# Four attention stages: the product of values of the head two back, moved between a head's first and second logits

## The chip, the cores and the metric

The kernel runs on one core of one Trainium2 chip. The metric is device time in microseconds (us) of one execution. TensorE is called PE in the views of the profile (PEld is its loading of weights), VectorE is DVE, ScalarE is ACT, GpSimd is POOL and SyncE is SP.

## What is computed

The program runs two small networks one after the other on a sequence of 512 tokens with 1024 features: four layers of the first (forgetting attention, a state-space mixer, a pooling mixer, forgetting attention again, each followed by a gated feed-forward), then two layers of the second (latent attention beside a state-space mixer, then a feed-forward). The change touches only the attention. Of the reference, cut:

```
def forgetting_attention(h, w_in, b_f, w_out):       # 16 heads of 64
    q, k, v, f_logit = split(h @ w_in)
    c = cumsum(log_sigmoid(f_logit + b_f))
    # in blocks of 128 queries:
    logits = q_b @ k.T * 64 ** -0.5 + c_b[:, None] - c[None, :]
    p = softmax(where(key <= query, logits, -inf))
    out = p @ v
    return out @ w_out

def causal_attention(q, k, v):                       # 8 heads, 96 wide keys, 64 wide values
    p = softmax(where(key <= query, q @ k.T * scale, min))
    return p @ v
```

## The kernel before

Every stage is written once per engine, as a list of instructions in a fixed order with explicit semaphore waits; no scheduler moves anything. `FoxAttention` (L1561) is the forgetting attention; `LatentAttention` (L1819) inherits its lists and replaces the logits, the values and the output tiles. Each runs twice.

A head s has four blocks of 128 queries, t = 0 to 3. Block t sees (t+1)*128 keys, so its logits are 128 x 128 up to 128 x 512. For each block:

- `logits(s, t)` on PE: products of queries and keys into one of two PSUM banks, 2 + t % 2, and a matmul with `futureb` that adds the causal mask. It waits (`exp_ready`) until the exponential of two blocks before has emptied its bank; the first block of a head also waits (`qk_low`, `gate_ready`) for the head's staged queries and keys. The forgetting stages use `L1619` to `L1621`, the latent stages `L1859` and `L1860`.
- the maximum of each row on DVE (`L1785`), the exponential with its row sums on ACT (`L1731`), the reciprocal of the sums on DVE (`L1770`), the scaling on POOL (`L1753`, signal `p_scaled`).
- `turn(s, t)` on PE (`L1630`): the t+1 square pieces of the scaled block are transposed into PSUM banks 4 to 6. When head s is turned (`p_turned`), ACT copies bank 5 to SBUF (`L1721`), and DVE copies banks 4 and 6 (`L1717`). Each copy counts `pt_ready` up by one.
- `times_v(s)` on PE (`L1642`): four matmuls, eight in the trace, multiply the turned probabilities of head s by its values into bank 7. It waits until `pt_ready` has all three copies of head s, and in an even head until the output of the pair before has been taken (`o_taken`, DVE `L1774`).

PE works on three heads at once: at head s it makes logits of s, turns s-1 and multiplies s-2. The copies of head s-2 stand in the lists of ACT and DVE behind the exponential and the maximum of block 0 of head s. `turn(s-1, 0)` waits for the same copies as `times_v(s-2)`, because it writes over the banks that they read.

In the forgetting stages PE also projects queries and keys of the next pair of heads between these steps (`project`, `L1302` to `L1304`): 12 matmuls of 128 x 512 behind block 2 and behind block 3 of an even head, 12 behind block 1 and 12 behind block 2 of an odd one. When the projection of a pair is done, ACT stages its high halves (`L1686` to `L1688`) and DVE its low halves (`L1696`, `L1698`), for the even head of the pair at block 2 of the odd head before. ACT and DVE also split the weights of the projection that follows (`L1257`, `L1264`), at block 1 of an odd head. The latent stages have no projection, no staging, and their weights' split only for the stage behind.

Of the kernel before, what the change touches and what calls it, by code (L numbers as in the profile page):

```python
# [320 lines left out]
class Stage:  # L321
# [10 lines left out]
    def tensor(self, e): pass  # L332
# [1228 lines left out]
class FoxAttention(Split):  # L1561
# [83 lines left out]
    def tensor(self, e):  # L1645
        self.project(e, 0, range(DK))
        for s in range(self.heads):
            p, even = s // 2 + 1, s % 2 == 0
            self.logits(e, s, 0)
            self.logits(e, s, 1)  # L1650
            self.project(e, p, () if even else (4, 5))
            if s:
                self.turn(e, s - 1, 0)
                self.turn(e, s - 1, 1)
            if s >= 2:
                self.times_v(e, s - 2)
            self.logits(e, s, 2)
            self.project(e, p, (0, 1) if even else (6, 7))
            if s:
                self.turn(e, s - 1, 2)  # L1660
            self.logits(e, s, 3)
            self.project(e, p, (2, 3) if even else ())
            if s:
                self.turn(e, s - 1, 3)
        for t in range(ST):
            self.turn(e, self.heads - 1, t)
        self.times_v(e, self.heads - 2)
        self.times_v(e, self.heads - 1)
# [1157 lines left out]
```

## Time and profile before

| | |
|---|---|
| time, three runs | median 4139.97 us, 4135.67 to 4144.59 |
| the profiled execution | 4140.44 us, span 4138.6 us |
| mean granted clock of PE | 0.953 |
| PE busy | 3785.0 us, 91% of the span |
| DVE, ACT, POOL busy | 2042.6, 1054.5 and 1074.4 us |

The rows of the trace below come from four views. The table of stretches gives for each stretch its length and the busy time of the engines in it. The view of waits tells which instructions of an engine stood idle, until which instruction of another one, how long in total, how often, and the longest. A timeline lists one engine's instructions by start, with equal neighbours merged, and in brackets the idle time before one and what ended it. Matmuls are pipelined: the end of one is modelled, and the next can start before it. The granted clock is the share of PE's full clock of 2.4 GHz that it was given; the trace has it at 1 or at one half.

The forgetting stages lie at 97 to 318 us and 2000 to 2212 us of the span, the latent stages at 2901 to 2971 and 3630 to 3705 us.

### The profile page before, as it was taken

The numbers are of one execution on the slowest core, as the hardware profiler recorded it, in microseconds if no ns is written. First come the engines' busy times: TensorE is split into PE (matmuls) and PEld (weight loads), VectorE is DVE, ScalarE is ACT, GpSimd is POOL, SyncE is SP. The second block draws the span as 40 slices with busy tenths as digits, with TensorE's granted clock in tenths as the row PEclk, the third lists the DMA queues.
The fourth block names the chain that finished last, engine by engine and source line by source line (L and its number), as shares of the span: only waits on it lengthen the run. The fifth ranks groups of instructions, "written<-read, shape, count | busy, mean of one in ns | idle before, by whom it ended". The sixth has DMA issues, their size and how long they took to land. (4 is left out here: it accounts for less than half of the span.)

```text
span 4138.6 us, 43842 instructions
## 1 busy us (share of the span) xinstructions
PE 3785.0 (91%) x16590; PEld 2848.2 (69%) x16590; DVE 2042.6 (49%) x2614; ACT 1054.5 (25%) x1444; POOL 1074.4 (26%) x835
## 2 busy tenths in 40 slices
PE   6889999958999979999888999897799999879999
PEld 5656888534488857887666888673478877347887
DVE  4446545664354566454445545565453355445334
ACT  2442222111121112222442212232321223232121
POOL 0343634321063506360242636001300000130000
PEclk9999999978999999999999999997899999889999
DMA  3113443210244425443111544220123322002332
GB/s 103 41 31 100 137 130 109 83 46 21 82 138 125 124 60 147 122 126 93 52 41 55 146 119 123 65 61 21 31 81 96 99 76 64 21 21 82 91 107 76
DMA packets 542972, 346.03 MB, mean 84 GB/s; under 512 B 32166, under 2 KB 522028, under 8 KB 542828
## 3 DMA queue, kind: packets, MB, share of 16 engines
q1 hardware_dynamic: 529004, 293.79, 25.0%
q0 software_dynamic: 13824, 50.34, 4.2%
q8 instruction: 88, 1.44, 0.1%
q14 instruction: 56, 0.46, 0.0%
HBM read 341.01 MB, written 3.08 MB: 83 GB/s over the span
## 5 line engine op out<-in xcount | busy, mean ns | idle before, releaser
L1302 PE MATMUL ps<-h_hi,w_hi 128*128 128x512 f32 x2880 | 1140.0, 396 | 37.7 <-DVE h_lo L1223 13.6
L1303 PE MATMUL ps<-h_lo,w_hi 128*128 128x512 f32 x2880 | 1124.2, 390 | 0.0
L1304 PE MATMUL ps<-h_hi,w_lo 128*128 128x512 f32 x2880 | 1124.1, 390 | 0.0
L1264 DVE TENSOR_TENSOR w_lo<-w,w_hi 128x2048 fp32r<-128x2048 f32 (+2 forms) x286 | 647.5, 2265 | 165.2 <-ACT w_hi L1257 163.4
L1257 ACT ACTIVATE w_hi<-w 128x2048 fp32r<-128x2048 f32 (+2 forms) x286 | 492.0, 1721 | 698.1 <-PE ps L1304 638.3
L1302 PEld LDWEIGHTS ps<-h_hi,w_hi 128*128 128x128 f32 x2880 | 543.3, 189 | 156.0 <-issue 39.4
L1304 PEld LDWEIGHTS ps<-h_hi,w_lo 128*128 128x128 f32 x2880 | 542.2, 188 | 114.6
L1303 PEld LDWEIGHTS ps<-h_lo,w_hi 128*128 128x128 f32 x2880 | 543.1, 189 | 108.0 <-issue 0.5
L1393 DVE TENSOR_TENSOR sg<-sg,ps 128x512 f32<-128x512 f32 x132 | 90.9, 689 | 720.5 <-ACT sg L1378 720.5
L1302 PE MATMUL ps<-a_hi,w_hi 128*128 128x512 f32 x1056 | 411.7, 390 | 0.0
L1304 PE MATMUL ps<-a_hi,w_lo 128*128 128x512 f32 x1056 | 410.9, 389 | 0.0
L1303 PE MATMUL ps<-a_lo,w_hi 128*128 128x512 f32 x1056 | 410.8, 389 | 0.0
L1378 ACT ACTIVATE sg<-ps 128x512 f32<-128x512 f32 x132 | 79.0, 598 | 1098.8 <-PE ps L1304 1098.7
L1175 POOL TENSOR_TENSOR w<-w,cact 128x1024 f32<-128x1024 f32 x96 | 184.9, 1926 | 448.6 <-PE ps L1361 448.3
L1177 POOL TENSOR_TENSOR w<-w 128x512 f32<-128x512 f32 x192 | 241.7, 1259 | 15.0
L1304 PEld LDWEIGHTS ps<-a_hi,w_lo 128*128 128x128 f32 x1056 | 198.2, 188 | 41.6
L1302 PEld LDWEIGHTS ps<-a_hi,w_hi 128*128 128x128 f32 x1056 | 198.3, 188 | 40.9
L1303 PEld LDWEIGHTS ps<-a_lo,w_hi 128*128 128x128 f32 x1056 | 198.3, 188 | 40.7
L1178 POOL TENSOR_TENSOR w<-w 128x128 f32<-128x128 f32 x96 | 196.7, 2049 | 7.5
L1753 POOL TENSOR_SCALAR misc<-misc,small 128x128 f32<-128x128 f32 (+3 forms) x128 | 138.2, 1086 | 202.8 <-DVE small L1770 202.5
L1166 POOL DMA_DIRECT2D w<-in_w_ada x96 | 88.8, 925 | 382.1 <-POOLq L2724 316.7
L1785 DVE TENSOR_REDUCE small<-ps 128x1 f32<-128x128 f32 x192 | 93.3, 487 | 187.4 <-PE ps L1621 119.6
(430 smaller groups left out, 4019.1 us busy)
## 6 DMA issues: line engine op xcount, KB each, us to landing
w<-in_ffn_w_gate_up SPq DMA_DIRECT2D x176, 512.0 KB
w<-in_w_ada POOLq DMA_DIRECT2D x96, 512.0 KB, 7.0
w<-in_ffn_w_down SPq DMA_DIRECT2D x64, 704.0 KB
w<-in_w_gate_up SPq DMA_DIRECT2D x88, 512.0 KB
w<-in_w_down SPq DMA_DIRECT2D x32, 704.0 KB
w<-in_fox_w_in SPq DMA_DIRECT2D x32, 512.0 KB
w<-in_w_in SPq DMA_DIRECT2D x14, 1024.0 KB
w<-in_fox_w_in SPq DMA_DIRECT2D x8, 1024.0 KB
```

The source lines that it names most:

```text
L1166: nc.gpsimd.dma_start(three(m.ada_w[:, u % 2, :]), self.source(u)).then_inc(m.sem["ada_in"], 16)
L1175: m.pool(e, tt(three(p), three(m.ada_w[:, u % 2, :]), c, ALU.mult))
L1177: m.pool(e, tt(p[:, 0:n], p[:, 0:n], p[:, n:2 * n], ALU.add))
L1178: tt(p[:, 0:P], p[:, 0:P], p[:, P:2 * P], ALU.add).then_inc(m.sem["ada_summed"], 1)
L1257: last = nc.scalar.activation(hi, raw, ACT.Copy)
L1264: last = nc.vector.tensor_tensor(lo, raw, hi.bitcast(F32), ALU.subtract)
L1302: nc.tensor.matmul(out, hi, a[0][:, k, :], start=k == 0, stop=False)
L1303: nc.tensor.matmul(out, hi, a[1][:, k, :], start=False, stop=False)
L1304: return nc.tensor.matmul(out, lo, a[0][:, k, :], start=False, stop=k == kt - 1)
L1393: m.dve(e, nc.vector.tensor_tensor(t, m.sg[:, par(j), 0, :], m.ps[:, par(j) * 2 + 1, :], ALU.mult))
L1753: nc.gpsimd.tensor_scalar(self.pb[s % 2][t], self.pb[s % 2][t], self.stat(self.ri, s, t), None, ALU.mult).then_inc(m.sem["p_scaled"], 1)
L1785: nc.vector.tensor_reduce(self.stat(self.nm, s, t), m.ps[:, 2 + t % 2, 0:(t + 1) * P], AX.X, ALU.max, negate=True).then_inc(m.sem["max_rea ...
```

## The change

In PE's list for a head, the call of `times_v(s-2)` moves from behind `turn(s-1, 1)` to a place between `logits(s, 0)` and `logits(s, 1)`. `FoxAttention.tensor` serves all four attention stages, so it moves in all of them. The other engines' lists stay as they are.

```
             self.logits(e, s, 0)
+            if s >= 2:
+                self.times_v(e, s - 2)
             self.logits(e, s, 1)
             self.project(e, p, () if even else (4, 5))
             if s:
                 self.turn(e, s - 1, 0)
                 self.turn(e, s - 1, 1)
-            if s >= 2:
-                self.times_v(e, s - 2)
             self.logits(e, s, 2)
```

In an odd head of a forgetting stage (here s = 3; `qk_63` holds its staged queries and keys, `sg` the turned probabilities) PE's list went, before:

```order
L1619 MATMUL ps<-qk_63 128x128 [waits exp_ready,gate_ready,qk_low]
L1620 MATMUL ps<-qk_63 128x128
L1621 MATMUL ps<-futureb,identb 128x128
L1619 MATMUL ps<-qk_63 128x256 [waits exp_ready]
L1620 MATMUL ps<-qk_63 128x256
L1621 MATMUL ps<-futureb,identb 128x128
L1302 MATMUL ps<-h_hi,w_hi_56 128x512
...
L1630 MATMUL ps<-consts,misc 128x128 [waits pt_ready,p_scaled]
L1630 MATMUL ps<-consts,misc 128x128 [waits p_scaled]
L1630 MATMUL ps<-consts,misc 128x128
L1642 MATMUL ps<-sg,act 64x512 [waits pt_ready]
```

And with the change, from the same first logits:

```order
L1621 MATMUL ps<-futureb,identb 128x128
L1642 MATMUL ps<-sg,act 64x512 [waits pt_ready]
L1642 MATMUL ps<-sg,act 64x384
L1642 MATMUL ps<-sg,act 64x256
L1642 MATMUL ps<-sg,act 64x128
L1619 MATMUL ps<-qk_63 128x256 [waits exp_ready]
L1620 MATMUL ps<-qk_63 128x256
L1621 MATMUL ps<-futureb,identb 128x128
L1302 MATMUL ps<-h_hi,w_hi_56 128x512
```

The four products, with their wait for the copies, have moved ahead of the second logits (three matmuls), the twelve matmuls of the projection and the three transposes of the two turns.

In an even head there is no projection between. With the change, from the first logits of head 2 (`qk_62`), PE's list goes:

```order
L1621 MATMUL ps<-futureb,identb 128x128
L1642 MATMUL ps<-misc,act 64x512 [waits pt_ready]
L1642 MATMUL ps<-sg,act 64x384
L1642 MATMUL ps<-sg,act 64x256
L1642 MATMUL ps<-sg,act 64x128
L1619 MATMUL ps<-qk_62 128x256 [waits exp_ready]
L1620 MATMUL ps<-qk_62 128x256
L1621 MATMUL ps<-futureb,identb 128x128
L1630 MATMUL ps<-consts,misc 128x128 [waits pt_ready,p_scaled]
```

The products have moved ahead of the second logits and the two turns, which stood before them.

In a latent head (`arena` holds queries, keys, probabilities and values; the lines with + are where the products stand now):

```order
 L1859 MATMUL ps<-arena 128x128 [waits exp_ready]
 L1860 MATMUL ps<-futureb,identb 128x128
+L1642 MATMUL ps<-arena 64x512 [waits pt_ready]
+L1642 MATMUL ps<-arena 64x384
+L1642 MATMUL ps<-arena 64x256
+L1642 MATMUL ps<-arena 64x128
 L1859 MATMUL ps<-arena 128x256 [waits exp_ready]
 L1860 MATMUL ps<-futureb,identb 128x128
```

They stood behind the two turns that follow the second logits here, as in the other stages.

## Rows read from the trace of the kernel before

**Rows 1.** Stretches: length, busy PE PEld DVE ACT POOL, PEclk, DMA; two pairs, two latent heads.

```profile
164.27:189.23 24.96, 22.24 (x108) 15.69 (x108) 11.87 (x27) 11.07 (x25) 11.08 (x12) 1.00 0.16 43
189.23:215.87 26.64, 23.92 (x109) 16.17 (x109) 11.89 (x27) 11.07 (x25) 11.08 (x12) 0.94 0.15 40
3662.89:3670.68 7.79, 6.45 (x32) 3.51 (x31) 3.67 (x12) 2.96 (x9) 4.31 (x5) 1.00 0.01 2
3670.68:3680.17 9.49, 8.15 (x33) 4.08 (x31) 3.15 (x11) 2.85 (x9) 4.30 (x5) 0.82 0.00 1
```

**Rows 2.** Waits of PE, 144.7 to 308 us: us in total, times, longest.

```profile
PE ps L1619 <- DVE qk L1698: 7.0, 6, 1.2
PE ps L1619 <- ACT misc L1731: 5.9, 7, 0.9
PE ps L1630 <- DVE sg L1717: 4.6, 7, 0.7
```

**Rows 3.** Timeline of PE, odd head 7: start, us, instruction, idle before.

```profile
203.93 0.23 PE L1621 MATMUL ps<-futureb,identb 128*128 128x128 bf16 x1
203.97 0.36 PE L1619 MATMUL ps<-qk 128*128 128x256 f32 x1
...
204.33 0.47 PE L1302 MATMUL ps<-h_hi,w_hi 128*128 128x512 f32 x1
...
207.18 0.49 PE L1630 MATMUL ps<-consts,misc 128*128 128x128 f32 x3
207.60 2.37 PE L1642 MATMUL ps<-sg,act 128*64 128x512 f32 x8
209.90 0.44 PE L1619 MATMUL ps<-qk 128*128 128x384 f32 x1
```

**Rows 4.** Timelines of DVE and ACT, the same odd head.

```profile
204.47 1.00 DVE L1717 COPY sg<-ps 128x512 f32<-128x512 f32 x2
205.39 0.41 DVE L1785 TENSOR_REDUCE small<-ps 128x1 f32<-128x256 f32 x1
...
208.32 2.29 DVE L1264 TENSOR_TENSOR w_lo<-w,w_hi 128x2048 fp32r<-128x2048 f32 x1 [2.44 <-ACT w_hi L1257]
210.63 0.56 DVE L1785 TENSOR_REDUCE small<-ps 128x1 f32<-128x384 f32 x1
...
204.88 0.59 ACT L1721 ACTIVATE sg<-ps 128x512 f32<-128x512 f32 x1
...
211.22 0.58 ACT L1731 ACTIVATE misc<-ps,small 128x384 f32<-128x384 f32 x1 [3.01 <-DVE small L1785]
...
213.42 0.59 ACT L1686 ACTIVATE qk<-ps 64x512 fp32r<-64x512 f32 x1 [1.53 <-PE ps L1304]
```

**Rows 5.** Timelines of PE and DVE, the start of even head 8.

```profile
215.87 0.33 PE L1619 MATMUL ps<-qk 128*128 128x128 f32 x1 [1.17 <-DVE qk L1698]
...
217.28 0.38 PE L1619 MATMUL ps<-qk 128*128 128x256 f32 x1 [0.90 <-ACT misc L1731]
...
218.50 0.52 PE L1630 MATMUL ps<-consts,misc 128*128 128x128 f32 x3 [0.65 <-DVE sg L1717]
218.95 1.07 PE L1642 MATMUL ps<-misc,act 128*64 128x512 f32 x2
...
221.25 0.44 PE L1619 MATMUL ps<-qk 128*128 128x384 f32 x1
...
217.94 0.41 DVE L1717 COPY sg<-ps 128x256 f32<-128x256 f32 x1
```

**Rows 6.** Timeline of PE, latent head 4 of the first latent stage.

```profile
2934.34 0.70 PE L1859 MATMUL ps<-arena 96*128 96x256 f32 x2 [0.87 <-ACT arena L1731]
2934.88 0.22 PE L1860 MATMUL ps<-futureb,identb 128*128 128x128 bf16 x1
2935.57 0.52 PE L1630 MATMUL ps<-consts,arena 128*128 128x128 f32 x3 [0.47 <-DVE arena L1717]
...
2938.32 0.91 PE L1859 MATMUL ps<-arena 96*128 96x384 f32 x2
```

More of the change, by code:

```diff
@@ L1649, in tensor @@
             self.logits(e, s, 0)
+            if s >= 2:
+                self.times_v(e, s - 2)
             self.logits(e, s, 1)
@@ L1654, in tensor @@
                 self.turn(e, s - 1, 1)
-            if s >= 2:
-                self.times_v(e, s - 2)
             self.logits(e, s, 2)
```

## The prediction

> **What bounds the kernel now.** I read first the table of stretches, then the waits of TensorE, then the engines' timelines head by head. The kernel has four attention stages: two of sixteen heads with a projection of the next pair's queries and keys inside (I call them the forgetting stages, after their name in the reference), and two of eight heads without it (the latent stages). One pair of heads, even and odd, takes 24.96 us in a forgetting stage, and TensorE works in 22.24 us of it [rows 1]. So TensorE paces these stages: DVE works 11.87 us of the pair, ACT and POOL about 11.1. A latent head takes 7.79 us, with TensorE at work in 6.45 [rows 1].
>
> TensorE's waits in the first forgetting stage are of three kinds, each once in a pair, and all at the start of an even head [rows 2]: for the low halves of the next queries and keys, ahead of the first logits (1.17 us each); for the last exponential of the head before, ahead of the second logits (0.90); for DVE's copy of the turned probabilities, ahead of the first transpose (0.65). An odd head has none. The reader should see there that 0.90 + 0.65 is what an even head pays today for the copies, and that in the odd head the same copies are made while TensorE is busy.
>
> The copies are the point. The product of values of head s-2 needs all three copies of its turned probabilities (semaphore pt_ready). ACT makes one after the exponential of (s,0), DVE makes two after the maximum of (s,0); so all stand behind the first logits of head s and none behind the second. TensorE's first transpose of head s-1 already waits for the same count, so the change adds no new condition. It moves the wait ahead of the second logits and, in odd heads, ahead of twelve projection matmuls.
>
> **Odd heads with a projection: 1.65 us each.** In head 7 TensorE has issued the first logits when the second start at 203.97; those and the projection fill 203.97 to 207.18, the two transposes take until 207.60, the product until 209.90 [rows 3]. ACT's copy ends at 204.88 + 0.59 = 205.47 and DVE's two at 204.47 + 1.00 = 205.47 [rows 4]. The release costs about 0.15: in the even head DVE's last copy ends at 217.94 + 0.41 = 218.35 and TensorE starts at 218.50 [rows 5]. So the product can start at 205.62, and TensorE stands still from 203.97: 1.65 us. All the work behind it is as long as before, so the third logits move from 209.90 to 211.55.
>
> Does the shift stay? The projection of this head feeds ACT's staging (L1686), which waits 1.53 us for TensorE today [rows 4], and through it the first logits of the next even head, which wait 1.17 us for the staged operands [rows 5]. Both waits are for a chain that starts at TensorE, so it moves whole; nothing swallows it. One thing could make it longer. DVE's and ACT's split of the next weights stands between the maximum of (s,1) and that of (s,2). From the one maximum to the other the row shows 205.39 to 210.63, 5.24 us, of which the split's DVE part is 2.29 [rows 4]. The second logits now end 3.95 us later (their start goes from 203.97 to 205.62 + 2.30 = 207.92), the maximum of (s,1) starts near 208.5, since DVE is free by then, and that of (s,2) near 213.75, instead of about 212.3, when its logits are there. The exponential of (s,2) then starts at 213.75 + 0.59 = 214.34 (211.22 less 210.63 is the 0.59) and keeps ACT to about 215.0; the staging is due at 213.42 + 1.65 = 215.07. It just fits: I take 0, and 0.2 us a head as the upper bound, 2.4 us for twelve heads. Heads 3, 5, ... 13 of both stages are twelve: 12 x 1.65 = 19.8 us.
>
> By the modelled end of the first logits (203.93 + 0.23 = 204.16 [rows 3]) the new gap would be 1.46 and not 1.65. The Trainium skill (Perfetto Trace Analysis, Tensor Engine Instruction) says that a matmul's end in the profile is computed and not observed; by the end the twelve would give 17.5 us. The trace shows the next matmul starting at 203.97, ahead of that end, so I count from start to start.
>
> **Even heads and the last head: 0.36 us each.** The wait for the copies is over at 218.50 in either order, since it hangs on the first logits alone. Before, only the turn (0.45 to 218.95) and the product (2.30 to 221.25) came behind it, because the second logits had been done in the wait, at 217.28 [rows 5]. After, the second logits come behind it too: 0.36 us by the odd head's 203.97 to 204.33 [rows 3]. The third logits move to 221.61. The maximum of (s,1) starts near 221.3, and the next that needs it is the fourth logits, behind a projection. Head 15 has no projection and behaves alike. Seven even heads and head 15, twice: 16 x 0.36 = 5.8 us.
>
> **Latent heads: 0.60 us each.** The same with longer logits: they start at 2934.34, their last matmul at 2934.88 [rows 6], and a matmul of that size is followed 0.06 later where nothing waits, so 0.60; by the modelled end (2935.57 - 0.47 - 2934.34) it would be 0.76, the upper bound. The product now starts at 2935.57, the third logits at 2938.92 instead of 2938.32. The fourth logits wait for the exponential of (s,1). From the start of a maximum to the end of its exponential it is 0.59 + 0.58 = 1.17 us for the larger (s,2) of the odd head [rows 4]; between the second and fourth logits stand two turns of 0.45 and less, and the third logits at 0.91 [rows 6], more than that; so no second wait. Six heads, twice: 12 x 0.60 = 7.2 us.
>
> Nothing else is issued by the moved step: four products (eight matmuls in the trace), no DMA, no other queue. Its own signal, pv_done, comes earlier (207.9 instead of 209.9 in an odd head), but no engine waits for it inside a stage. Order alone: 19.8 + 5.8 + 7.2 = 32.8 us, with bounds 28 (0.2 us less in each of the odd and latent heads) and 38 (the 2.4 above and 0.16 more in each latent head).
>
> **The clock.** A pair at a mean granted clock of 1.00 takes 24.96 us, one at 0.94, where a part ran at 1.2 instead of 2.4 GHz, 26.64 [rows 1]: 1.68 us for one fall. Of the ten pairs from heads 4 to 12 of both stages, seven show a fall, each behind the waits of the even head (1.17 + 0.90 + 0.65). Latent heads, with 0.87 + 0.47 of waits [rows 6], show one in 2 of 12, at 9.49 instead of 7.79 us [rows 1]: 1.70. The odd heads of the forgetting stages, with no wait, show none. The change makes all three worse: the even head waits 1.17 and then 2.1 in one piece, the latent head about 2.1 (2933.47 to 2935.57) in one piece, the odd head 1.65. Between the nearest rows (2 of 12 at 1.34 us, 7 of 10 at 2.72 us), I take 5 of 12 for the odd heads, 7 of 12 for the latent ones (5 more than now), 13 of 14 for the even ones (3 more than now), and 1 for the two last heads: 14 more falls, 14 x 1.68 = 23.5 us. The bounds are none more, 0, and all 12 + 10 + 4 + 2 = 28, 47 us.
>
> Sum: 32.8 + 23.5 = 56.3 us. The profiled execution took 4140.4 us (1.8 more than its span, which the change leaves alone), so it would take 4196.7; the median of the three timed runs, 4139.97, lies 0.5 below it, which changes nothing: 4197 us, 1.4% slower.
>
> **The rivals.**
> A, the clock does not follow: falls stay as many, and only the order counts. For it: at the same 1.34 us of waiting, ten of twelve latent heads kept the full clock. Against: the waits become longer and come together. 4140 + 33 = 4173 us.
> B, the clock falls behind nearly every product: 4140 + 33 + 47 = 4220 us. For it: seven of ten even heads already fall. The Trainium skill (TensorE: Matmul & The Clock Gate, A second HAM failure mode: psum-queue depth-cycling) tells of a kernel whose TensorE idles briefly between groups of matmuls often enough that its clock goes up and down; by that every head would pay once, which is this case. The trace agrees in part, with its 0.94. Against: the odd heads' 1.65 us is a single wait with dense work on both sides.
> C, the other side: in the forgetting stages the arriving weights set the pace, through the split, and TensorE only fills the time; then its new waits there come out of time that it would wait anyway, and only the latent 7.2 us are left: 4147.6 us, no difference that can be told. It decides if the next chunk lands later than the exponential of (s,1), where ACT starts the split. Against: no wait of TensorE in this stretch is for split weights [rows 2], and TensorE works 22.24 us of 24.96.
> D, the change doesn't do what it says, because the copies are ready earlier than I think in most odd heads: then only 5.8 + 7.2 and the falls of the even and latent heads (8 x 1.68) are left, 4167 us. Against: the copies stand behind the first logits on both engines.
>
> **Chances.** My forecast 0.60, A 0.16, B 0.18, D 0.03, C 0.02, and 0.01 for anything that ends faster. The range that leaves out 2 in 10 or less takes in most of A and of B: 4170 to 4220. A measurement of this kernel can tell about 0.2% (8 us) from no change; faster by that 0.01, within it 0.02, slower 0.97.
>
> **What would show it.** In the profile after: in odd heads a wait of about 1.65 us between the first logits and the product, released by ACT's or DVE's copy, and none ahead of the projection; in even heads one wait of about 2.1 us where two stood; in latent heads a spacing of 8.4 us where the clock is full, and of 10.1 where it falls; and more stretches at half clock in the four stages, none elsewhere. I would be wrong in the order's part if a pair at full clock took less than 26.5 us or more than 27.5 (24.96 + 1.65 + 0.36 = 26.97), and in the clock's part if falls in the four stages did not rise by 7 to 22.

## The result and the profile after

The changed kernel took 4183.9 us (median of four runs, 4181.59 to 4186.95) against 4139.74 us for the kernel before: a ratio of 1.0107, 95% interval 1.0089 to 1.0124. That is 44 us slower; 57 were forecast. The profiled execution took 4183.99 us, its span 4182.2.

The four attention stages first, from the first logits of a stage to the end of its last product. The table of stretches of the kernel before (length, busy time of PE, PEld, DVE, ACT and POOL, granted clock of PE, DMA):

```profile
111.46:318.03 206.57, 179.31 (x816) 121.80 (x816) 93.50 (x205) 87.41 (x198) 86.76 (x93) 0.93 0.13 36
2005.28:2213.01 207.73, 181.45 (x816) 122.65 (x816) 93.51 (x205) 87.38 (x198) 86.77 (x93) 0.91 0.13 36
2901.77:2973.72 71.95, 57.43 (x240) 31.12 (x240) 29.31 (x84) 26.32 (x74) 34.44 (x32) 0.88 0.00 1
3631.05:3707.03 75.98, 61.44 (x240) 32.06 (x240) 29.30 (x84) 26.33 (x74) 34.43 (x32) 0.83 0.00 1
```

The same stages after:

```profile
111.52:331.87 220.35, 180.47 (x816) 123.11 (x816) 93.60 (x205) 87.18 (x198) 86.87 (x93) 0.91 0.12 34
2023.03:2243.34 220.31, 180.41 (x816) 123.09 (x816) 93.59 (x205) 87.18 (x198) 86.88 (x93) 0.91 0.12 34
2929.29:3010.39 81.10, 63.07 (x240) 34.23 (x240) 29.88 (x84) 26.43 (x74) 34.50 (x32) 0.79 0.00 1
3667.89:3750.59 82.70, 64.17 (x240) 33.88 (x240) 29.85 (x84) 26.33 (x74) 34.51 (x32) 0.78 0.00 1
```

The lengths add up to 562.2 us before and 604.5 after: 42.2 of the 43.5 us by which the span grew lie here. The stage time lost to the clock, each length times what its granted clock lacks to 1, is 54.7 us before and 74.9 after: 20 us of the 42 are clock. The other 22 are the order of the work. (From here on "stage sum" is the sum of the four lengths in one profiled execution. It is steadier than the whole time, for a reason that the last section shows. Stages that an edit left alone varied too: the forgetting ones from 206.1 to 207.7 us, the latent ones from 71.8 to 76.0, in the profiled executions of the kernel before and of the three partial kernels below.)

A fall is here a short stretch in which the granted clock drops from 1 to one half. Single heads without a fall show the order alone. Before, an even and an odd head (8 and 9) of a forgetting stage at full clock:

```profile
215.87:228.64 12.77, 11.22 (x55) 7.93 (x55) 5.85 (x15) 5.41 (x14) 6.78 (x7) 1.00 0.00 1
228.64:240.83 12.19, 11.03 (x57) 7.76 (x55) 6.02 (x12) 5.66 (x11) 4.30 (x5) 1.00 0.26 86
```

After: an even head at full clock (head 2), one with a fall and one with a fall twice as long, an odd head, then a latent head at full clock and one with a fall:

```profile
136.57:149.40 12.83, 10.81 (x54) 7.83 (x55) 5.29 (x14) 5.30 (x14) 6.78 (x7) 1.00 0.14 35
220.32:234.68 14.36, 12.33 (x55) 8.24 (x55) 5.86 (x15) 5.41 (x14) 6.78 (x7) 0.88 0.12 31
248.26:263.92 15.66, 13.63 (x54) 9.07 (x55) 5.85 (x15) 5.41 (x14) 6.78 (x7) 0.78 0.06 21
234.68:248.26 13.58, 11.04 (x58) 7.80 (x55) 6.03 (x12) 5.62 (x11) 4.32 (x5) 1.00 0.18 54
2982.97:2991.05 8.08, 6.08 (x32) 3.49 (x31) 3.76 (x12) 2.96 (x9) 4.32 (x5) 1.00 0.01 2
2963.54:2973.27 9.73, 7.72 (x32) 4.18 (x31) 3.77 (x12) 2.96 (x9) 4.32 (x5) 0.82 0.00 0
```

At full clock the odd head went from 12.19 to 13.58 us (+1.39), the even head from 12.77 to 12.83 (+0.06), the latent head from 7.79 [rows 1] to 8.08 (+0.29). TensorE's busy time in the odd head is the same, 11.03 and 11.04 us by the modelled ends: what was added is waiting.

The timeline of PE in odd head 9 after, which answers to [rows 3]:

```profile
234.93 0.23 PE L1621 MATMUL ps<-futureb,identb 128*128 128x128 bf16 x1
236.53 2.37 PE L1642 MATMUL ps<-sg,act 128*64 128x512 f32 x8 [1.37 <-DVE sg L1717]
238.83 0.39 PE L1619 MATMUL ps<-qk 128*128 128x256 f32 x1
...
239.22 0.48 PE L1302 MATMUL ps<-h_hi,w_hi 128*128 128x512 f32 x1
...
242.05 0.49 PE L1630 MATMUL ps<-consts,misc 128*128 128x128 f32 x3
242.30 0.42 PE L1619 MATMUL ps<-qk 128*128 128x384 f32 x1
...
245.38 0.39 PE L1304 MATMUL ps<-h_hi,w_lo 128*128 128x512 f32 x1
```

And DVE and ACT beside it, answering to [rows 4]:

```profile
235.48 1.00 DVE L1717 COPY sg<-ps 128x512 f32<-128x512 f32 x2
...
235.88 0.59 ACT L1721 ACTIVATE sg<-ps 128x512 f32<-128x512 f32 x1
...
245.65 0.19 ACT L1731 ACTIVATION_READ_ACCUMULATOR misc<-ps,small 128x1 f32 x1
245.81 0.59 ACT L1686 ACTIVATE qk<-ps 64x512 fp32r<-64x512 f32 x1
```

The new wait stands where it was expected: the copies end at 236.48 and 236.47, the product starts at 236.53, and the projection stands behind it. The last two rows are the squeeze of the split weights: ACT is done with the exponential of (s,2) at 245.84 by its row, and the staging follows at once (245.81). TensorE's last projection matmul ends at 245.77, and the staging starts 0.04 us behind it, as it did before, when ACT still waited. So both are ready at the same time.

The product of the latent head at full clock:

```profile
2985.42 2.37 PE L1642 MATMUL ps<-arena 128*64 128x512 f32 x8 [2.00 <-DVE arena L1717]
```

TensorE's waits in the first forgetting stage, 144.7 to 331 us, answering to [rows 2]:

```profile
PE ps L1642 <- DVE sg L1717: 22.4, 13, 2.0
PE ps L1619 <- DVE qk L1698: 7.0, 6, 1.2
```

Thirteen products wait now, for 22.4 us. Within the heads the waits of the second logits and the transposes (5.9 + 4.6 before [rows 2]) are gone, and the one for the staged operands is as it was. One more row of this view, 2.4 us ahead of the transposes, belongs to the stage's end, which [rows 2] leaves out.

### The profile page after: what moved, and what is told of

It reads as the page before. It is cut to its first block and busy times, and to the rows that moved or that the text cites. A ratio compares the mean times of both kernels' runs of the same rounds, so it can differ in the third digit from the quotient of the medians.

```text
span 4182.2 us, 43842 instructions
## 1 busy us (share of the span) xinstructions
PE 3794.8 (91%) x16590; PEld 2854.8 (68%) x16590; DVE 2037.2 (49%) x2614; ACT 1054.1 (25%) x1444; POOL 1073.4 (26%) x835
```

## The experiments

In each kernel the lists of the other engines are those of the kernel before unless the diff shows them. Each kernel was profiled once, and counts of falls are counts in that one execution; ratios are to the kernel before, timed in the same session.

**Odd heads alone.**

```
+            early = not even and p < self.n
             self.logits(e, s, 0)
+            if s >= 2 and early:
+                self.times_v(e, s - 2)
...
-            if s >= 2:
+            if s >= 2 and not early:
                 self.times_v(e, s - 2)
```

> The product moves only in the twelve odd heads with a projection. Theory 1 (the new wait of the odd head costs 1.39 us, as the trace after shows, and leads to no fall of the clock): 12 x 1.39 = 17 us, 4157 us, with about ten falls behind even heads as before. Theory 2 (the odd heads' waits are also what makes the clock fall behind the even heads, by taking work out of the stretch between them): 17 us and two to four more falls, 4160 to 4164 us, and pairs with no fall become rare.

Measured: 4162.13 us, ratio 1.0068 (1.0046 to 1.0090). The two forgetting stages (rows of the table of stretches):

```profile
111.69:331.25 219.56, 183.82 (x816) 123.64 (x816) 93.51 (x205) 87.22 (x198) 86.85 (x93) 0.91 0.12 34
2023.44:2242.68 219.24, 183.63 (x816) 123.50 (x816) 93.50 (x205) 87.18 (x198) 86.87 (x93) 0.91 0.12 34
```

They are 24.5 us longer than before; 12 x 1.39 = 16.7 are order. No odd head shows a fall, but 12 of 14 even heads do, with 10 before, in an order that did not change for them; in the kernel with only the latent heads changed (below), whose forgetting stages are those of before, it is 10 again. Four of the twelve falls are twice as long as the others, as in the changed kernel; before, and with only the latent heads changed, it was three and two of the ten. So theory 2 holds: the odd heads' wait makes the clock fall, in other heads.

**Even and last heads alone.** The same edit with `early = self.n and (even or p >= self.n)`.

> The product moves only in the even heads and the last head of the forgetting stages. Theory 1 (in an even head the order costs 0.06 us where the clock stays, and the longer wait in one piece brings the falls): 16 x 0.06 = 1 us, and up to four more falls in even heads and two in the last ones, 1.6 us each: 4141 to 4151 us. Theory 2 (the prediction's 0.36 us a head, no more falls): 4146 us, with the third logits of a clear even head 0.36 us later than before. The two overlap in time; the third logits of a clear head (5.38 us behind the first before) tell them apart: 5.49 by theory 1, 5.74 by theory 2.

Measured: 4143.78 us, ratio 1.0033 (1.0011 to 1.0055). The timeline of PE in even head 8:

```profile
215.07 0.33 PE L1619 MATMUL ps<-qk 128*128 128x128 f32 x1 [1.17 <-DVE qk L1701]
...
217.62 1.07 PE L1642 MATMUL ps<-misc,act 128*64 128x512 f32 x2 [2.03 <-DVE sg L1720]
...
219.92 0.39 PE L1619 MATMUL ps<-qk 128*128 128x256 f32 x1
...
220.33 0.50 PE L1630 MATMUL ps<-consts,misc 128*128 128x128 f32 x3
220.58 0.42 PE L1619 MATMUL ps<-qk 128*128 128x384 f32 x1
```

The third logits come 5.51 us behind the first: theory 1, for the order. The falls did not rise in even heads (8 of 14, before 10), against theory 1; both last heads have one now, behind the wait. The stage sum is 561.3 us, 0.9 less than before, in an execution of 4139.89 us that lies below this kernel's median: the trace shows that the order costs next to nothing here, and not where the median's 6 us come from.

**Latent heads alone.** `early = not self.n`.

> The product moves only in the latent stages. Theory 1 (most of the latent loss is the clock: 9 of 12 heads with a fall instead of 2): 12 x 0.29 + 7 x 1.65 = 15 us, 4155 us. Theory 2 (order alone, the prediction's 0.60 us a head, falls by chance): 4147 us with about 2 falls; at the measured 0.29 us 4143.

Measured: 4159.25 us, ratio 1.0057 (1.0036 to 1.0079). The two latent stages:

```profile
2902.74:2984.79 82.05, 63.52 (x240) 33.72 (x240) 29.86 (x84) 26.32 (x74) 34.51 (x32) 0.79 0.00 1
3642.26:3724.95 82.69, 64.16 (x240) 33.89 (x240) 29.85 (x84) 26.32 (x74) 34.50 (x32) 0.78 0.00 1
```

16.8 us more than before, of which 12 x 0.29 = 3.5 are order; ten of twelve heads have a fall, with two before. Theory 1 holds: the latent loss is mostly clock.

**The product ahead of the turns.** Before's order, but with the calls of `times_v` and of the two turns exchanged.

> The product stands ahead of the two turns of its head, but behind the second logits and the projection, in all stages. Both wait for the same copies, so no wait moves. Theory 1 (going from a transpose to the product costs TensorE about 0.17 us, and that is saved when logits or a projection stand ahead of the product): 40 x 0.17 = 7 us faster, 4133 us. Theory 2 (the changeover only moves, since the transposes then follow the product): 4140 us, no change.

Measured: 4138.01 us, ratio 0.9995 (0.9964 to 1.0025): no difference that can be told. Single heads at full clock, even, odd and latent:

```profile
213.01:225.53 12.52, 11.06 (x55) 7.90 (x55) 5.85 (x15) 5.41 (x14) 6.77 (x7) 1.00 0.00 1
225.53:237.69 12.16, 10.98 (x57) 7.66 (x55) 6.00 (x12) 5.65 (x11) 4.28 (x5) 1.00 0.26 86
2932.11:2939.65 7.54, 6.30 (x33) 3.48 (x32) 3.15 (x11) 2.85 (x9) 4.29 (x5) 1.00 0.00 0
```

0.25 us less in even and latent heads, 0.03 in odd ones. So neither theory holds as it was put: the time saved appears where the product follows a wait, and not where it follows a projection. The stage sum fell by 12.4 us, of which some 7 are order by these heads, but the whole time does not show it.

**The changed kernel with fill.** Matmuls into banks that are free at that point, in TensorE's waits, from head 2 on (written out here; in the kernel a helper holds these lines):

```
+            if self.n and even:
+                e.wait_ge(m.sem["exp_ready"], m.at("exp_ready", ST * s - 1))
+                m.keep_warm(2, 4)
             self.logits(e, s, 0)
+            if self.n and even:
+                if s >= 4:
+                    e.wait_ge(m.sem["o_taken"], m.at("o_taken", s // 2 - 1))
+                m.keep_warm(7, 5)
+            if not self.n:
+                m.keep_warm(0, 7)
             if s >= 2:
                 self.times_v(e, s - 2)
```

> The changed kernel, with matmuls that compute nothing needed put into TensorE's waits of the even and the latent heads: four ahead of an even head's first logits, five ahead of its product, seven ahead of a latent head's product. The waits keep their length; only TensorE's idleness goes. Theory 1 (about half of the 44 us are falls of the clock): the falls go but for the two last heads, some 21 of them at 1.6 us: about 4150 us, with even heads at 12.8 us and latent ones at 8.1 throughout. Theory 2 (the loss is the order, and the falls cost time that TensorE would wait anyway): 4180 us or more, since the fill itself may hold up the product.

**The kernel before with fill.** Four ahead of the first logits (bank 2) and two behind the second (bank 7) of even heads; three and one in bank 0 in latent heads.

> The kernel before, filled in the same way: four ahead of an even head's first logits, two behind its second, three and one in a latent head. Theory 1: ten falls in even heads and two in latent ones go: about 4118 us; the distance to the changed kernel with fill is then the order alone, 12 x 1.39 in odd, 14 x 0.06 in even and 12 x 0.29 in latent heads and some 1.4 for the last heads' falls, 22 to 24 us. Theory 2: no change, 4138 us, and a distance of 40 us or more.

Measured: 4143.45 us with the change, ratio 1.0018 (0.9991 to 1.0045), and 4144.39 us without it, 1.0003 (0.9967 to 1.0039). The whole times alone would speak for no difference; the ten times of the second lie in two groups, five at 4115.8 to 4130.5 and five at 4158.3 to 4173.8, the profiled one among the latter (last section). The stage sums, with the change and without:

```profile
sum 562.71, PE 493.36 PEld 317.47 DVE 246.87 ACT 227.08 POOL 242.73; mean PE 123.34 PEld 79.37 DVE 61.72 ACT 56.77 POOL 60.68
```

```profile
sum 546.03, PE 490.70 PEld 312.21 DVE 245.54 ACT 227.29 POOL 241.84; mean PE 122.67 PEld 78.05 DVE 61.38 ACT 56.82 POOL 60.46
```

Fill took 41.8 us out of the changed kernel's stages and left its order as it was (12.85, 13.58 and 8.08 us for even, odd and latent heads): with a fall in one of the 40 heads, the clock's share is gone, and 17 us remain against the other kernel with fill, which still has four falls. The stage time lost to the clock, reckoned as above, is 29.3 us with the change and 35.3 without, so the order's distance is 17 + 6 = 23 us, within the forecast 22 to 24. Theory 1 holds for the stages; the whole times cannot show it.

**Copies ahead of the maximum and the exponential,** in the changed kernel:

```
                 i = ST * s + t
+                if t == 0 and s >= 2:
+                    self.turned(e, s - 2, copy, 0)
+                    self.turned(e, s - 2, copy, 2)
                 e.wait_ge(m.sem["logits_ready"], ...)
...
-                    if s >= 2:
-                        self.turned(e, s - 2, copy, 0)
-                        self.turned(e, s - 2, copy, 2)
```

and the same for ACT's copy, ahead of its wait for the maximum.

> The changed kernel, with the copies of the turned probabilities of the head two back put ahead of the maximum (DVE) and of the exponential (ACT) of a head's first block, instead of behind them. Theory 1 (the product's wait for the copies is the cost): the copies end some 0.4 us earlier, the wait in odd heads goes from 1.4 to about 1.0 us and in the other heads from 2.0 to about 1.6; 40 heads x 0.4 = 16 us, about 4168 us. Theory 2 (the exponential of the first block is as late then as the copies were, and the second and third logits wait for it): no gain, 4180 to 4190 us.

Measured: 4146.4 us, ratio 1.0030 (1.0003 to 1.0057), 22 us better than theory 1 expected. An odd head's product and two latent ones:

```profile
2077.41 2.37 PE L1642 MATMUL ps<-sg,act 128*64 128x512 f32 x8 [0.87 <-DVE sg L1717]
```

```profile
2942.83 2.37 PE L1642 MATMUL ps<-arena 128*64 128x512 f32 x8 [1.64 <-DVE arena L1717]
...
2950.26 1.72 PE L1642 MATMUL ps<-arena 128*64 128x512 f32 x4 [1.36 <-ACT arena L1721]
```

The odd head's wait went from 1.37 to 0.87 us, the latent one's from 2.00 to 1.36 and 1.64. The copies are what the product waits for. The part not expected is the clock: at these waits no latent head has a fall any more, and the long falls of the even heads are gone. The stage sum is 561.5 us, 43 less than in the changed kernel, and the time lost to the clock in it 49.1 us instead of 74.9; the 17 that are left are the order, as theory 1 has it.

**The product behind the second logits, ahead of the projection,** against the changed kernel:

```
             self.logits(e, s, 0)
-            if s >= 2:
-                self.times_v(e, s - 2)
             self.logits(e, s, 1)
+            if s >= 2:
+                self.times_v(e, s - 2)
             self.project(e, p, () if even else (4, 5))
```

> The product stands one step later than in the change: behind the second logits, still ahead of the projection and the turns. Theory 1 (what counts is how much work stands between the first logits and the product while the copies are made): the odd head's wait shrinks by the 0.36 us of the second logits, from 1.37 to about 1.0 us by the modelled end, so an odd head takes 13.2 us instead of 13.58 or 12.19; even and latent heads go like those with the product ahead of the turns, 12.5 and 7.5 us. 12 x 1.0 - 14 x 0.28 - 12 x 0.26 = 5 us slower than before in order alone, and some more falls: 4143 to 4152 us. Theory 2 (any place ahead of the projection costs the odd head the same, as the projection itself then ends later): 13.58 us, 4150 to 4160.

Measured: 4150.01 us, ratio 1.0023 (1.0002 to 1.0044). An odd head takes 13.22 us, with a wait of 1.01:

```profile
232.82 2.37 PE L1642 MATMUL ps<-sg,act 128*64 128x512 f32 x8 [1.01 <-DVE sg L1717]
```

Theory 1: the wait shrinks by the 0.36 us of the logits put ahead of it. The stage sum is 566.5 us, 4.2 above before, where 5 were forecast for the order; the time lost to the clock is that of before.

**Early copies, the product ahead of the turns, and fill** (four matmuls ahead of an even head's first logits, three behind a latent head's), then the same without fill.

> A version that should beat both: the product behind the second logits and the projection but ahead of the two turns, the copies ahead of the maximum and the exponential of the first block, and the fill (four ahead of an even head's first logits, three behind a latent head's first). By theory 1: 7.8 us from the turns' place (0.28 us in even, 0.26 in latent, 0.03 in odd heads), up to 0.4 us in each of 28 even, latent and last heads, about 10 us, and 12 to 20 us of falls: 4100 to 4110 us. If the copies are not what ends the wait in even heads (the exponential of the head before comes first), the 10 us are missing: 4115 us.

> The version that beat both, without its fill: the copies early and the product ahead of the turns. By theory 1 the order's part stays (even heads 12.3 us, latent 7.1 to 7.2, odd 12.16 where the clock is full) and the falls behind even heads come back, seven or so more than with fill: about 4122 us, between the kernel before and the version with fill. If the fill gave nothing, 4111.

Measured: with fill 4111.0 us, ratio 0.9947 (0.9919 to 0.9974); without 4114.07 us, 0.9930 (0.9916 to 0.9944), each against the kernel before in its own session. Both are faster than the kernel before, by 0.5 to 0.7%; the changed one lies 1.1% above it. The stage sums are 529.4 and 529.5 us, 33 less than before. So the fill gave nothing here that can be told, against what I expected; copies and turns did it. The turns' place alone had taken 12.4 us out of the stages, so the early copies give some 20 on top of it; 16 to 18 of the 33 are clock. Early copies in before's order, with the turns first, were not run.

## Why the prediction was right, and where its sizes were off

The direction, the place and the mechanism held, and the time (4183.9) lies in the range, 13 us below the forecast. But by the prediction's own sign the order's part was wrong: a pair at full clock takes 12.83 + 13.58 = 26.41 us, just below the 26.5 that it named. The sign for the clock's part held: from the third head of each stage on, 23 heads fall behind their waits for 12 before, eleven more, between 7 and 22. By its steps:

- **Odd heads.** The wait is there and nothing swallows it, but it costs 1.39 us and not 1.65. Two pieces were mis-sized. The release took 0.05 us (236.48 to 236.53), not the 0.15 read off a transpose. And "all the work behind it is as long as before" was wrong: the two turns took 0.42 us when the product followed them [rows 3] and take 0.25 now (242.05 to 242.30), when logits do. Going from transposes to the product had cost 0.17 us, and the new wait hides it. From start to start, reckoned like the 1.65 from 0.04 us behind the last matmul of the first logits, the wait is 1.56 us, and 1.56 - 0.17 = 1.39. The product ahead of the turns showed the same from the other side: the saving appears behind a wait only.
- **Start to start or modelled end.** The Trainium skill (Perfetto Trace Analysis, Tensor Engine Instruction) says that TensorE's end times are estimated. The trace after agrees: the turns end at 242.54 by their row, and the logits behind them start at 242.30. The choice was not what made the term too large. The count by the end (1.46 a head, 17.5 us) would have come nearer to the 16.7, but by luck: what it leaves out is about what the turns save.
- **Even and latent heads.** 0.06 us for 0.36 and 0.29 for 0.60, by the same two pieces: in even head 8 of the kernel with even heads alone, the second logits do come behind the wait (219.92 to 220.33), but the product starts 2.55 us behind the first logits where the transpose had come at 2.63 [rows 5], and the turns take 0.25 for 0.45. (Head 8 grew by 0.08 there; the 0.06 compares two different heads.) In a latent head a third piece comes in: the third logits, which now follow transposes and not the product, are 0.10 us shorter.
- **The squeeze.** "It just fits" was right to 0.04 us; that the odd head would have grown with a longer split is likely, but no run shows it.
- **Order in all.** 12 x 1.39 + 14 x 0.06 + 12 x 0.29 = 21 us, and about 1 for the last heads: 22 for 32.8. This is the step that failed in size, and it makes up 11 of the 13 us between forecast and measurement; the clock is 3.5 of them, and 1.3 by which the span grew outside the four stages go the other way. (The upper bound of the order was summed wrongly, too: 32.8 + 2.4 + 12 x 0.16 is 37 and not 38. Nothing hangs on it.)
- **The clock.** 20 us for 23.5. The sum was nearly right by luck, from parts that were not: falls behind 12 of 14 even heads (13 expected), 9 of 12 latent ones (7), both last ones (1), and none of the twelve odd ones (5): eleven more falls for fourteen, at a price that the one fall of 1.68 us did not show, since four of the even heads' falls are twice as long (three before). I had reckoned each wait by its own length; the odd heads' wait showed its effect in the even heads, which fall more often when the odd heads change alone.
- **The rivals.** A (no more falls) is out by the 20 us of clock. B (a fall behind nearly every product) holds for even and latent heads and fails for odd ones; what the Trainium skill (TensorE: Matmul & The Clock Gate, A second HAM failure mode: psum-queue depth-cycling) tells of short idle stretches is borne out for the first two alone, by these counts. C and D are out by the odd heads' wait, in its place, for the copies that were named.

The three partial kernels add up to the whole as far as the stages can tell: the stages that each one changes grow by 24.5, -0.9 and 16.8 us, 40 together, where the whole change makes 42. The sums over all four stages change by 21.1, -0.9 and 15.0, which is 35, but the missing 5 us lie in stages that those kernels left alone. Not settled: the medians of the whole times rose by 24.5, 6.2 and 21.6 us, 52 together, for 44.

## What to carry to other kernels

Before moving work ahead on an engine that executes in order, ask not whether its inputs will come in time but what stands between their trigger and it: here the copies were triggered by the first logits, and the projection had covered them. A wait on the bounding engine can cost twice, once as idle time and once more where it makes the clock fall, even in stretches that the edit doesn't touch. If a product must wait for copies, move the copies up in their engines' lists: in the changed kernel that won back most of the loss, and with the product ahead of the turns it gave 0.5 to 0.7%, where that place of the product alone had given nothing that the whole time shows.

## What the runs showed of the hardware

A granted clock that falls in one stretch, and stays, can outweigh an edit. In the kernel before with fill, the state-space mixer, which no kernel here changed, ran at half clock almost throughout in the profiled execution, 0.52 on average where the kernel before had 0.78. The table of stretches, for the kernel before and then for that one:

```profile
850.00:1010.00 160.00, 106.51 (x870) 73.07 (x866) 86.96 (x188) 26.97 (x40) 47.43 (x35) 0.78 0.14 31
```

```profile
850.00:1010.00 160.00, 118.16 (x678) 79.19 (x678) 71.33 (x171) 19.71 (x30) 44.59 (x35) 0.52 0.11 27
```

The same instructions between the two forgetting stages took 1728.2 us there and 1687.2 in the kernel before. The two groups of that kernel's whole times lie some 40 us apart, so differences under 0.3% had to be read from the stages. That the other four long times have the same cause was not traced.

A single wait of 1.56 us (1.37 by the modelled end) in dense work led to no fall in 36 odd heads of three kernels. In latent heads, by the modelled end, 2.0 us in one piece led to a fall in 9 and 10 of 12, 1.36 to 1.64 us to none of 12, and 0.87 + 0.47 us to 2 of 12 in the kernel before and none of 12 where only odd heads were changed. With spare matmuls inside the same 2.0 us none of 12 fell.

The step from transposes to the product of 64 columns cost TensorE about 0.17 us, and a wait in front of it hides that. The step from a projection cost less: in the odd head with the product ahead of the turns, the product starts 0.32 us behind the start of the last projection matmul, where these follow one another by 0.22 or 0.23.

```profile
203.90 0.39 PE L1303 MATMUL ps<-h_lo,w_hi 128*128 128x512 f32 x1
204.12 0.39 PE L1304 MATMUL ps<-h_hi,w_lo 128*128 128x512 f32 x1
204.44 2.37 PE L1642 MATMUL ps<-sg,act 128*64 128x512 f32 x8
206.74 0.55 PE L1630 MATMUL ps<-consts,misc 128*128 128x128 f32 x3
```

The turns behind it then take 0.30 us (206.74 to 207.04) and not 0.25, so the two steps cost nearly what the one had.
